# Opening and first products in one region: conditioning in four column tiles, h made and multiplied by token group

## The diff under test

Regions 1 and 2 become one. Its parts:

- **Conditioning.** w_ada is taken in rounds of two sections (2048 columns) and in slices of 128 rows. The four groups of 512 columns of a slice go to four column tiles of the array and to four quarters of one PSUM bank; `silu_c` is padded from 9 columns to 32. The first round has room for all 8 slices at once, in the place of h (`w_ada_first`); the other two have four slots. The rows come back by four transposes on PE out of `ada_rows`, now 128 x 512, not through DRAM.
- **Order of the opening.** SP loads c first, then two slices, the other parameters, six slices. ACT starts its norms after silu; the bounds of the forget gate are made after the last tile. PE alternates one slice and one tile.
- **h by token group.** DVE, ACT and POOL make h for 384 tokens at a time, and product 0 waits for each group's halves.
- **Behind the products** the four chunk results per turn become one copy, four transposes and two sums.
- In region 3 the load and the transposes of the other sections go, and the gates' transposes stand 16 matmuls earlier.
- The scratch for descriptors of POOL's transfers, of which there are none, is made smaller.

```diff
+        before_h = ExitStack()
+        wada_first = sb(before_h, "w_ada_first", [P, KD, 2 * D])
+        before_h.close()
         h = sb(top, "h", [P, 2, KD, T], F32R)
...
+            cs = sb(ctx, "silu_c", [P, KD, 32])
+            wada = sb(ctx, "w_ada_slice", [P, SLICES, ROUND])
+            arow = sb(ctx, "ada_rows", [P, HALF])
...
+                    rows_in(6, 0, io["c_prompt"].rearrange("b (k p) -> (b k) p", p=P), "c_in")
+                    rows_in(6, KD, io["c_sample"].rearrange("b (k p) -> (b k) p", p=P), "c_in")
+                    for k in range(2):
+                        first_slice(k)
...
+                    for k in range(2, KD):
+                        first_slice(k)
                     for s in range(2):
                         ws.load(sp, 0, s, w_in[:, s * P:(s + 1) * P])
 
-                    sp.wait_ge(sem("ada_row"), 4 + SLOTS)
-                    for n in range(2):
-                        sp.dma_start(ada_scratch[1 - n], arow[:, n, :]).then_inc(sem("ada_out"), 16)
-                    sp.wait_ge(sem("ada_out"), 32)
-                    sp.dma_start(ack[:, :, :], ada_rows(0, 2)).then_inc(sem("ada_back"), 16)
...
+                                hold(sp, "ada_done", i * KD + (m + 1))
+                                sp.dma_start(wada[:, m % SLICES, :], ada_w[m * P:(m + 1) * P, bass.ds(i * ROUND + ROUND, ROUND)]) \
+                                    .then_inc(sem(f"wada_slice{m % SLICES}"), 16)
...
+                    act.wait_ge(sem("c_T"), 1)
+                    act.activation(cs[:, :, 0:C], by_channel(pcol[:, 1, 2 * P:2 * P + C * KD]), ACT.Silu).then_inc(sem("cs"), 1)
...
+                    for g in range(NG):
+                        for k in range(KD):
+                            act.wait_ge(sem("h_full"), g * KD + k + 1)
+                            act.activation(h[:, 0, k, piece(g)], M[:, k, piece(g)], ACT.Copy).then_inc(sem("h_hi"), 1)
...
+                    for g in range(NG):
+                        if g == NG - 1:
+                            for n, (op, par) in enumerate(((ALU.mult, scale1), (ALU.add, shift1))):
+                                dve.tensor_tensor(sample, sample, par[:, :, 1:C].unsqueeze(3).to_broadcast([P, KD, NB, LS]), op) \
+                                    .then_inc(sem("h_sample"), 1)
...
+                        for k in range(KD):
+                            prompt = M[:, k, g * G:min((g + 1) * G, NP_)]
+                            dve.tensor_scalar(prompt, prompt, scale1[:, k, 0:1], shift1[:, k, 0:1],
+                                              ALU.mult, ALU.add).then_inc(sem("h_full"), 1)
+                        for k in range(KD // 2, KD):
+                            low_part(dve, g, k, "h_lo_dve")
...
+                    def ada_slice(k, w):
+
+                        for j in range(4):
+                            last = pe.matmul(pada[32 * j:32 * j + 32, :], cs[:, k, :], w[:, j * HALF:(j + 1) * HALF],
+                                             start=(k == 0), stop=(k == KD - 1))
+                        return last
...
+                        for i in range(4):
+                            last = pe.transpose(pcolumns[:, i * P:(i + 1) * P], arow[:, i * P:(i + 1) * P], ident[:, :])
+                        last.then_inc(sem("ada_T"), 1)
...
+                        pe.wait_ge(sem(f"wada_in{k}"), 16)
+                        last = ada_slice(k, wada_first[:, k])
+                        if k == KD - 1:
+                            last.then_inc(sem("ada_first"), 1)
+                        transposes(pe, "in", k // 2, k % 2, xn, pT)
...
+                        g, j = divmod(run, 3)
+                        if j == 0:
+                            pe.wait_ge(sem("h_lo_pool"), (g + 1) * KD // 2)
+                            pe.wait_ge(sem("h_lo_dve"), (g + 1) * KD // 2)
+                        elif j == 2 and g < NG - 1:
+                            pe.wait_ge(sem("h_hi"), (g + 2) * KD)
...
-                    steps = {2: ada_columns, 4: gate_rows, 6: "in", 7: 0, 9: 1, 10: 2, 12: 3, 14: "kd", 16: "o", 32: "ms"}
+                    steps = {2: gate_rows, 6: "in", 7: 0, 9: 1, 10: 2, 12: 3, 14: "kd", 16: "o", 32: "ms"}
```

More of the change, by code:

```diff
@@ L290, in build_trunk @@
         bada = cols[:, o_bada:o_bada + 6 * KD].rearrange("p (s k) -> p s k", k=KD)
[L291 to L301, removed]
         def by_channel(ap):
             return ap.rearrange("p (c k) -> p k c", k=KD)
+        N_QFI = 3 * H
+        ROUND = 2 * D
+        SLICES = 4
+        ada = sb(mixer, "ada_rest", [P, 4, C * KD])
         ctx = ExitStack()
         with ctx:
[L308 to L311, removed]
+            rows = sb(ctx, "param_rows", [P, 7, P])
+            cs = sb(ctx, "silu_c", [P, KD, 32])
+            wada = sb(ctx, "w_ada_slice", [P, SLICES, ROUND])
+            arow = sb(ctx, "ada_rows", [P, HALF])
             tiny = sb(ctx, "lb_steps", [P, 8, H])
@@ L376, in _ @@
                                        base=0, pattern=[[-1, P]], channel_multiplier=1).then_inc(sem("ident"), 1)
+                    pool.wait_ge(sem("consts"), 2)
                     for s in range(2):
                         ws.split(pool, 0, s, KD)
-                    for k in range(KD // 2):
-                        low_half(pool, k)
+                    for g in range(NG):
+                        for k in range(KD // 2):
+                            low_part(pool, g, k, "h_lo_pool")
+                    with pool.Fori(0, 2, 1) as i:
+                        for n in range(2, 8):
+                            ws.split(pool, i * 3 + n // 2, n % 2, KD)
                 @block.scalar
@@ L658, in _ @@
                         if s == 1:
[L659 removed]
+                            keep_rows(i + 1)
+                            dve.wait_ge(sem("ada_T"), i + 2)
+                            for n in range(2):
+                                dve.tensor_tensor(ada[:, 2 * i + n, :].rearrange("p (c j i) -> p c j i", j=2, i=4), ada_columns(n),
+                                                  ada_bias(2 + 2 * i + n), ALU.add).then_inc(sem("ada_sum"), 1)
+                @block.tensor
@@ L1001, in state_product @@
                         last.then_inc(sem("s_mm"), 1)
-                    def ada_columns():
-                        pe.wait_ge(sem("ada_back"), 16)
-                        for n in range(4):
-                            last = pe.transpose(pada[:, n * C * KD:(n + 1) * C * KD], ack[:, n, :], ident[0:C * KD, 0:C * KD])
-                        last.then_inc(sem("ada_T"), 1)
                     def gate_rows():
```

330 lines of the change are left out of this document (138 added, 192 removed).

## What the kernel has to compute

```python
cs = jax.nn.silu(c)
ada = cs @ w_ada[l] + b_ada[l]                     # (9, 6144)
sh1, sc1, gt1, sh2, sc2, gt2 = jnp.split(ada[:, None, :], 6, axis=-1)
h = rmsnorm(x, g_pre_mix[l]) * (1.0 + sc1) + sh1
m, S, cb = token_mixer(h, ...)     # h @ w_in: q | f | i | g | b | c | v, recurrence, short conv, w_o
x = x + gt1 * rmsnorm(m, g_post_mix[l])
h = rmsnorm(x, g_pre_ffn[l]) * (1.0 + sc2) + sh2
ff, fb = conv_ffn(h, ...)          # w_up, gated convolution, w_down
x = x + gt2 * rmsnorm(ff, g_post_ffn[l])
```

## Where the time went without the edit

| | us |
|---|---|
| median of 3 runs (lowest to highest) | 2021.4 (2020.13 to 2027.13) |
| profiled execution, span from first to last instruction | 2021.1 |
| PE busy / weight loads | 1849.2 (91%) / 1694.3 (84%) |
| DVE, ACT, POOL busy | 871.4, 404.4, 622.8 |
| mean granted clock of PE | 0.962 |
| end of region 1's work, start of product 0 | 81.6, 82.3 |
| end of product 11, start of product g | 293.4, 300.9 |

### Profiler output for the unedited kernel

One profiled execution on the slowest core, in us unless ns is written; L12 is line 12 of the kernel. 1 busy time (PEld: TensorE's weight loads), 2 busy tenths in 40 slices (PEclk: granted clock), 3 DMA queues, 4 the chain that ended last, 5 costly groups with the idle time before them and its releaser, 6 DMA issues. The chain is left out here.

```text
span 2021.1 us, 26109 instructions
## 1 busy us (share of the span) xinstructions
PE 1849.2 (91%) x9986; PEld 1694.3 (84%) x9986; DVE 871.4 (43%) x1103; ACT 404.4 (20%) x617; POOL 622.8 (31%) x297
## 2 busy tenths in 40 slices
PE   6499989888789899999988779999999999999996
PEld 2378779788778799999966679999999999999994
DVE  2511113465666620021143354554555564564556
ACT  5222221122222221110033311011111101101103
POOL 0412232111111123333324444333333432432424
PEclk9799998999998999999999989999999999999998
DMA  8153433301201011121121221101101101101204
GB/s 287 56 167 134 146 106 92 103 27 37 64 27 38 11 47 36 42 84 36 31 94 73 94 73 63 42 21 62 42 21 62 42 21 62 46 26 53 83 21 150
DMA packets 159277, 137.40 MB, mean 68 GB/s; under 512 B 4511, under 2 KB 143422, under 8 KB 159220
## 3 DMA queue, kind: packets, MB, share of 16 engines
q1 hardware_dynamic: 156142, 124.69, 19.8%
q10 hardware_dynamic: 3078, 11.95, 1.6%
HBM read 117.21 MB, written 19.41 MB: 68 GB/s over the span
## 5 line engine op out<-in xcount | busy, mean ns | idle before, releaser
L168 PE MATMUL p_up<-h,wup_halves 128*128 128x384 f32 x3168 | 553.0, 337 | 5.7 <-SPq L124 5.7
L168 PEld LDWEIGHTS p_up<-h,wup_halves 128*128 128x128 f32 x3168 | 551.4, 189 | 6.8 <-issue 6.0
L153 POOL TENSOR_TENSOR ws_halves<-ws_raw,ones 128x1024 fp32r<-128x1024 f32 (+1 forms) x60 | 102.2, 1703 | 738.7 <-PE p_ring L168 266.7
L1670 PE MATMUL p_down<-w_down_halves,mlp_hidden 128*128 128x512 f32 x1188 | 275.9, 393 | 6.4 <-DVE mlp_hidden L1752 3.4
L1670 PEld LDWEIGHTS p_down<-w_down_halves,mlp_hidden 128*128 128x128 f32 x1188 | 223.6, 189 | 56.1 <-DVE middle L1758 6.9
L168 PE MATMUL p_mix<-h,ws_halves 128*128 128x384 f32 x1152 | 206.1, 338 | 10.6 <-SPq L124 6.6
L168 PEld LDWEIGHTS p_mix<-h,ws_halves 128*128 128x128 f32 x1152 | 203.4, 191 | 11.7 <-issue 11.7
L168 PE MATMUL p_ring<-h,ws_halves 128*128 128x384 f32 x864 | 188.4, 365 | 7.9 <-SPq L124 5.2
L1758 DVE TENSOR_TENSOR middle<-middle,p_down 128x512 f32<-128x512 f32 x198 | 135.5, 687 | 121.4 <-PE p_down L1670 118.2
L168 PE MATMUL p_proj<-h,ws_halves 128*128 128x384 f32 x864 | 155.5, 339 | 24.1 <-SPq L533 24.1
L168 PEld LDWEIGHTS p_proj<-h,ws_halves 128*128 128x128 f32 x864 | 152.0, 191 | 28.5 <-SPq L533 24.2
(11 more groups left out here) (216 smaller groups left out, 1833.7 us busy)
## 6 DMA issues: line engine op xcount, KB each, us to landing
wup_raw<-w_up SPq DMA_DIRECT2D x44, 512.0 KB, 3.9
w_ada_chunk<-w_ada SPq DMA_DIRECT2D x16, 1024.0 KB, 5.3
ws_raw<-w_in SPq DMA_DIRECT2D x28, 512.0 KB, 6.5
w_down_raw<-w_down SPq DMA_DIRECT2D x11, 1024.0 KB, 6.1
w_ada_halves<-w_ada SPq DMA_DIRECT2D x4, 2048.0 KB, 10.8
ws_raw<-w_bgate SPq DMA_DIRECT2D x16, 512.0 KB, 3.9
k_logf_v_scratch<-middle ACTq DMA_DIRECT2D x12, 576.0 KB, 2.9
x_after_mixer_scratch<-x_tile_mid SPq DMA_DIRECT2D x9, 512.0 KB, 2.6
```

The source lines that it names most:

```text
L153: pool.tensor_tensor(hi, raw, ones[:, 0:1].to_broadcast([P, k * P]), ALU.mult).then_inc(sem(self.name + "_hi"), 1)
L168: last = pe.matmul(out[:, 0:G], self.halves[:, s, a, kt * P:(kt + 1) * P], moving[:, b, kt, g * G:(g + 1) * G], start=(j == 0 and kt == 0) ...
L1670: last = pe.matmul(pdn[:, half, :], ff[:, a, f, t * P:(t + 1) * P], wd[:, b, f, half * HALF:(half + 1) * HALF], start=(j == 0 and f == 0), ...
```

## Timing with the edit

The kernel now needs 1.7% less time.

| | before | changed |
|---|---|---|
| median (lowest to highest), us | 2021.09 (2020.13 to 2027.13) | 1988.5 (1985.4 to 1992.74) |
| profiled execution: time, span | span 2021.1 | 1986.83, 1984.7 |
| mean granted clock of PE | 0.962 | 0.953 |
| first multiplication of h | 58.96 | 62.18 |
| end of product 0 | 97.64 | 91.97 |

The ratio is 0.9827, interval 0.9809 to 0.9846: faster by 32.6 us, or 1.7%. The number was forecast at 1988. The way to it was not the one forecast, as the rows show. They are from one execution each.

A forecast was written before the change was run, and what follows sets the result against it. PE was taken as the bound, except in the opening, where ScalarE's norms set the chain. Terms -2.2 - 7.7 - 23.5 + 1.2 - 0.7 = -32.9 on the 2021.1 us span gave 1988, range 1978 to 1999.

The forecast's parts named there:

- behind the border: After the first 301 us: program the same but for a few instructions, so no change in time.
- opening, to the first multiplication: Start until h is first multiplied: ScalarE's norms set the chain; 56.8 us against 58.96, -2.2.
- h and product 0: Making h by token groups with product 0 started inside it: 31.0 us against 38.7, -7.7.
- sixteen slices: Conditioning matmuls behind the products: 32.8 us against 56.3, pairs at 4.0 and singles at 2.2, -23.5.
- transposes, border: Added PE transposes and waits +1.2; at the border near 293 us, a transfer and four transposes fewer, -0.7.
- the landing of x: Opening: an x tile takes 6.4 us from request to use, so 4.9 us per tile.
- The bound of 8 us: Opening's slow bound: x landings of 8 us put the first multiplication of h at 63 us, a loss of 4.
- What follows the ninth Square: Opening's end: last norm, transposes, tile copy, lower-bound steps, conditioning rows' copy and sums, up to the first multiplication at 56.8.
- the next tile's first entry can then start only beside this tile's second: Conditioning slices: f32's two entries stagger the column tiles, each matmul costing one entry; pairs 4.0 us; chance 0.50.
- all four tiles side by side: Rival for the conditioning slices: full overlap, pairs 1.9 and singles 1.0, 15.4 us in all, about 1972; chance 0.22.
- drain between tiles: Rival: each change of column tile drains the array; 2022 at 0.15 us per change, 2050 at 0.44; chance 0.07.
- missing overlap: Rival: column tiles do not overlap, so the sixteen slices gain nothing; 2012 us; chance 0.21.

The follow-up runs named there:

- tile_major: Changed kernel with each pair of slices behind a product issued tile by tile instead of slice by slice; 1991.99 us.
- one_tile: Changed kernel with all four matmuls of a slice on the first column tile, same count and size; 2031.45 us, ratio 1.0042.
- before_h_moved: Kernel before with only a smaller descriptor scratch (736 bytes), which puts h at byte 8352 instead of 24000; 2031.77 us, ratio 1.0035.
- after_h_moved: Changed kernel with 288 unused bytes below h, which put h at byte 8640 instead of 8352; 1980.97 us, ratio 0.9793.

## Looking back

### Why the prediction was right, and where it was wrong

The number was right, the sum behind it wasn't: it was luck. The slices gave 17.6 us more than forecast; the opening, 5.4 worse, and the 10.7 behind the border, which the sum had at nothing, took 16.1 of it back. The forecast also added 0.3 to the span for the median, where it was 3.8. By its own steps, on the profiled spans:

| step | forecast | measured |
|---|---|---|
| opening, to the first multiplication | -2.2 | +3.2 |
| h and product 0 | -7.7 | -8.9 |
| sixteen slices | -23.5 | -41.1 |
| transposes, border | +0.5 | -0.3 |
| behind the border | 0 | +10.7 |
| sum | -32.9 | -36.4 |

- **Opening.** Right: the norms start near 6 us (7.05), and x starves behind the slices. The term that was mis-sized is the landing of x, taken as 6.4 from the one tile that had met full engines; it was 7.7. Two tiles then take 7.7 + 3.45, 5.6 each, and eight of them give 45. They took 44.3. How much of it an execution has is chance in part: the same opening came out 4 us later in tile_major. The bound of 8 us, a loss of 4, was the better estimate: a row for one moment of a full queue is no row for fifty microseconds of it. What follows the ninth Square had been put at 11.3 and took 10.8.
- **h and product 0.** 29.8 us for 31.0. The groups took 7.7, 7.8 and 9.8 (62.18, 69.90, 77.69 and 87.5, the last end) where 7.9 and 10.1 stood; the cold first and last groups of matmuls were there (6.02 and 5.83 against 4.46), and the wait between them was 5.22.
- **Slices.** Here a step failed: "the next tile's first entry can then start only beside this tile's second". I had read "in program order" from rows in which all entries stand on one and the same tile, where nothing else can be seen. The trace shows the four first entries together, then the four second ones; tile_major shows that the order of issue does not matter, one_tile that it is the tiles. Pairs of 1.86 and singles of 1.00 make 15.2, not 32.8. The rival "all four tiles side by side" came true, to within 0.2 us of its 15.4, and I gave it 0.22. The Trainium skill's rule for tiles ("TensorE: Matmul & The Clock Gate", Part 3) was on its side; it should have weighed more than an order that no row could show.
- **No drain between tiles, no missing overlap.** Both rivals are out by the same rows.
- **Behind the border.** Here the other step failed: "behind them the program is the same but for a few instructions". Its instructions are, its addresses aren't, and I priced the moved buffers at nothing. They cost 10.7 us, a third of the gain: 10.5 in w_up, 1.6 out of `branch`, less 0.5 in p_m; the rest is within the scatter. before_h_moved and after_h_moved show it for h; it is `silu_c` leaving its place below h, and not the smaller scratch. Without it the changed kernel would be at 1981 (measured) or, with `branch` in place too, about 1979 (an estimate).

With the slices at 15.2 the forecast span would have been 1970.6; the opening adds 5.4 to it, h takes off 1.2, transposes and border 0.8, and what lies behind the border adds 10.7: 1984.7, the span measured.

### What to carry to other kernels

Small products (9 rows out, 512 columns in) that go to four column tiles ran 3.75 times as fast here, in f32 and in both orders of issue tried. A change that adds, removes or resizes a buffer moves those allocated above it, and may slow matmuls that it doesn't touch: compare the distance from start to start of the unchanged products before crediting or blaming the edit, and try a pad of some hundred bytes. Where the DMA engines are full, ask for a small transfer several ahead: with x three ahead the landings got longer, 9.0 us for 7.7, and the opening shorter by 10.5. And check a sum by its terms: this one was right to half a microsecond and wrong in three of five.

### What was not expected of the hardware

- The same matmul stream ran at 173.3 or 176.7 ns per matmul of 384 columns, and at 229 or 233 ns per one of 512, by where its operands lie in SBUF; the first at a granted clock of 1.00 either way.
- The first entries of four matmuls on four column tiles started 6.7 ns apart, and the two entries of an f32 matmul did not hold up the next tile.
- DVE operations on 4 columns took up to 2.20 us instead of 0.16 while POOL worked on 1024 columns; a chain of eight of them and three of ACT went from 2.1 to 6.1 us.
